# The first layer's output product: two blocks of 256 features side by side and then whole blocks, in place of two blocks of 512

## The chip, the cores and the metric

The kernel runs on one core of one Trainium2 chip. The time is that of the device, in microseconds (us), from one launch; where several runs are given, their median. The profile is of one execution of its own.

## What is computed

Three layers over one sequence of 256 tokens with 2,048 features in f32: the two of the first block (pooling and sparse attention; attention in a window), then a layer with three branches and an MLP, then a final norm. The first layer, cut to what matters here:

```python
def even_layer(x, norm_g, w_in, pool_w, pool_scale, q_gain, k_gain, w_out, rel_bias):
    h = rms_norm(x, norm_g) @ w_in
    ...
    py = jnp.einsum('btgc,gcd->btgd', pooled, pool_w) * pool_scale
    py = jax.nn.silu(p_gate) * py                    # 1024 features
    o = dsa_attention(q, k, dv, iq, ik, iw, rel_bias, topk)
    dy = jax.nn.silu(d_gate) * o                     # 1024 features
    return x + jnp.concatenate([py, dy], axis=-1) @ w_out    # 2048 x 2048
```

The next layer starts with `rms_norm(x, norm_g) @ w_in` on the result.

## The kernel before, in words

**Layout.** Activations lie with features on the 128 partitions: X holds 16 tiles of 128 features by 256 tokens. A product `h @ w` is made in f32 precision from two parts of each operand, a high part and what is left over, both read as fp32r: high by high, high weight by low activation, low weight by high activation. H2 and G2 hold the two parts of an activation tile side by side, so that one matmul of 512 columns multiplies a high weight by both; the low weight takes one of 256 columns.

**The stream of weights.** All weights come in 784 subs of 128 partitions by 1,024 columns (512 KB), in the order in which they are used. SP loads them into the eight slots of RAW, in order, each when `subs_used` says that its slot is free. ACT makes the high part (L861, into one of the four slots of WH, when `highs_used` says that TensorE is done with the sub four before), DVE the low part (L1236, over RAW), TensorE uses both. ACT and DVE run four subs ahead of TensorE in their written order. A sub of an output product holds four tiles of the contraction (k) by 256 features, or in the paired form two tiles by 512 features.

**Blocks.** `gemm` makes one block of 256 features in one half of GP (PSUM): it takes the high parts of its four subs (L471, 32 matmuls of 512 columns) and then their low parts (L480, 32 of 256 columns). With `tiles` or `ready` it does so sub by sub. The two halves of GP take turns, so `open_block` waits until the block before the last has been freed (`psum_free`). `gemms(1, G2)` is four such blocks.

**The first layer's output product** is the last step of the layer. Its activations are in G2: the pool product's eight tiles (0 to 7, made in two halves from P0 and P1, the two subs before it) and attention's eight tiles (8 to 15). DVE counts them in `gl_ready`: 1 and 2 are attention's tiles 8 to 11 (a half of the tokens each), 3 the first half of 12 to 15, 4 the pool's tiles 0 to 3, 5 its tiles 4 to 7, 6 the rest of 12 to 15. `L1_OUT_TILES` puts the tiles in the order 8 to 11, 0 to 3, 4 to 7, 12 to 15. `gemm_pair` then makes two blocks of 512 features, each a whole half of GP, side by side: six subs of the first, six of the second, two of the first, two of the second, each sub as 24 matmuls of 256 columns (`three`, L428 to L430). Its waits are

```python
                        if b == 0 and j % 2 == 0:
                            pe.wait_ge(gl_ready, waits[j // 2])
```

with `waits` = (2, 4, 5, 6). Four blocks of 256 features follow.

**The other queues in this phase.** Each engine has its part of `tick1(n)`, the attention's work cut into steps; ticks 80 and 81 lie in the pool product, 82 and on in the output product, and the last step that does anything is 84. On ACT and DVE, `paired_residual_blocks` writes out the order: 14 splits, each with a tick, the sum of the first block to X (`add_wide_residual`, L1318), then splits, sums and the parts of the next layer's H2 (`h_hi` on ACT, L905; `h_lo` on DVE, L1303) in turn; single blocks are added by `add_residual` (L1325, L1326). POOL squares X for the next norm in groups of four tiles, each when `psum_free` says so.

In `weight_stream` the host lays the subs out in the order of use; `paired` gives the order of `gemm_pair`.

## Time and profile before

| | us |
|---|---|
| median of 3 runs | 2302.56 (2301.32 to 2302.81) |
| the profiled execution's own time | 2302.94 |
| its span, first to last instruction | 2301.1 |
| TensorE busy | 2288.4 |
| DVE busy | 1504.5 |
| ACT busy | 1190.0 |
| POOL busy | 116.8 |

The span is what lies between the first and the last instruction of the profiled execution; the rest of its time is around it. Busy time is the sum over an engine's instructions without overlaps. The mean granted clock of TensorE is 0.998 of full speed.

### The profile page before, as it was taken

What the parts mean: (1) busy time and instruction counts of PE and PEld (TensorE: products, weight loads), DVE (VectorE), ACT (ScalarE), POOL (GpSimd) and SP (SyncE); (2) the same over time, 40 slices, a digit from 0 to 9 for tenths busy, and PEclk for the clock granted to TensorE, in tenths of its full rate; (3) what the DMA queues carried; (4) which work ended last, traced back from release to release, by engine and by line L of the source; (5) the groups of instructions that cost most, each with busy time, mean ns of one, the idle gap of its engine ahead of it and who ended that gap; (6) DMA issues with size and microseconds to landing.
All of it is one profiled execution on the core that took longest, in us unless ns stands there. A gap on an engine that the chain in (4) does not pass through costs nothing.

```text
span 2301.1 us, 34871 instructions
## 1 busy us (share of the span) xinstructions
PE 2288.4 (99%) x12716; PEld 1964.1 (85%) x12716; DVE 1504.5 (65%) x1791; ACT 1190.0 (52%) x1608; POOL 116.8 (5%) x95
## 2 busy tenths in 40 slices
PE   9999999999999999999999999999999999999998
PEld 8888898887898888898888888888888888888887
DVE  8678868776768555789655555577655655655655
ACT  6446844577864445557544444444544544543543
POOL 0004012000012000000000000012000000000000
PEclk9999999999999999999999999999999999999999
DMA  7555545444546555455766665555565565555564
GB/s 252 177 173 175 176 169 187 166 166 164 173 151 220 187 184 166 164 196 186 251 193 195 193 192 192 184 173 206 182 199 182 183 210 187 188 201 176 194 203 140
DMA packets 117523, 429.00 MB, mean 186 GB/s; under 512 B 13391, under 2 KB 13671, under 8 KB 116888
## 3 DMA queue, kind: packets, MB, share of 16 engines
q1 hardware_dynamic: 114048, 415.29, 53.4%
q0 software_dynamic: 2688, 11.62, 1.5%
q8 instruction: 88, 1.44, 0.2%
q10 hardware_dynamic: 664, 0.36, 0.1%
q14 instruction: 35, 0.29, 0.0%
HBM read 425.04 MB, written 2.18 MB: 186 GB/s over the span
## 4 chain that ended last, share of the span: by engine, by line
PE 98%; ACT 1%; DVE 1%; issue 0%; DVEq 0%; POOL 0%; ACTq 0%; POOLq 0%
PE GP L471 36%; PE GP L497 34%; PE GP L480 19%; PE GP L428 1%; PE GP L429 1%; PE GP L430 1%; PE PT L586 1%; PE LOG L607 1%; PE OP L627 1%; ACT WH L861 0%; PE OP L649 0%; PE LOG L668 0%; PE OP L436 0%; ACT L L967 0%; PE PT L436 0%
## 5 line engine op out<-in xcount | busy, mean ns | idle before, releaser
L1236 DVE TENSOR_TENSOR WL<-RAW,WH 128x1024 fp32r<-128x1024 f32 x784 | 967.5, 1255 | 478.1 <-ACT WH L861 474.7
L861 ACT ACTIVATE WH<-RAW 128x1024 fp32r<-128x1024 f32 x784 | 816.6, 1056 | 630.1 <-PE GP L497 386.1
L471 PE MATMUL GP<-H,WH 128*128 128x512 f32 x3168 | 748.0, 392 | 0.0
L471 PEld LDWEIGHTS GP<-H,WH 128*128 128x128 f32 x3168 | 587.3, 188 | 126.8 <-issue 7.3
L480 PEld LDWEIGHTS GP<-H,WL 128*128 128x128 f32 x3168 | 394.1, 192 | 15.0 <-issue 6.6
L480 PE MATMUL GP<-H,WL 128*128 128x256 f32 x3168 | 404.6, 284 | 0.0
L497 PE MATMUL GP<-WH,G 128*128 128x512 f32 x1280 | 316.9, 389 | 0.0
L497 PEld LDWEIGHTS GP<-WH,G 128*128 128x128 f32 x1280 | 240.0, 188 | 49.7
L497 PE MATMUL GP<-WH,H 128*128 128x512 f32 x896 | 222.3, 390 | 0.0
L497 PEld LDWEIGHTS GP<-WH,H 128*128 128x128 f32 x896 | 167.6, 188 | 34.5
L497 PE MATMUL GP<-WL,G 128*128 128x512 f32 x640 | 171.7, 389 | 0.0
L1267 DVE TENSOR_TENSOR S<-GP,LO 128x512 f32<-128x512 f32 (+1 forms) x97 | 66.9, 690 | 134.6 <-ACT LO L885 134.1
L885 ACT ACTIVATE LO<-GP 128x512 f32<-128x512 f32 x99 | 58.8, 594 | 183.9 <-PE GP L480 182.7
L497 PEld LDWEIGHTS GP<-WL,G 128*128 128x128 f32 x640 | 120.1, 188 | 24.9
L471 PE MATMUL GP<-G,WH 128*128 128x512 f32 x512 | 119.8, 390 | 0.0
L497 PE MATMUL GP<-WL,H 128*128 128x512 f32 x448 | 119.8, 389 | 0.0
L471 PEld LDWEIGHTS GP<-G,WH 128*128 128x128 f32 x512 | 95.0, 188 | 19.0
L497 PEld LDWEIGHTS GP<-WL,H 128*128 128x128 f32 x448 | 84.1, 188 | 17.5
L428 PE MATMUL GP<-G,WH 128*128 128x256 f32 x272 | 77.9, 286 | 0.0
L429 PE MATMUL GP<-G,WH 128*128 128x256 f32 x272 | 76.9, 283 | 0.0
L430 PE MATMUL GP<-G,WL 128*128 128x256 f32 x272 | 76.9, 283 | 0.0
L905 ACT ACTIVATE H<-X,small 128x256 fp32r<-128x256 f32 x64 | 28.2, 500 | 72.0 <-DVE X L1326 66.2
(255 smaller groups left out, 1550.1 us busy)
## 6 DMA issues: line engine op xcount, KB each, us to landing
RAW<-w_dram SPq DMA_DIRECT2D x784, 512.0 KB, 4.3
B<-bias_rows POOLq DMA_DIRECT2D x14, 512.0 KB, 5.4
GATE_B<-gates_dram POOLq DMA_DIRECT2D x3, 1024.0 KB, 7.7
X<-x_dram SPq DMA_DIRECT2D x4, 512.0 KB, 7.8
y_dram<-Y SPq DMA_DIRECT2D x4, 512.0 KB, 2.9
GAIN<-final_dram POOLq DMA_DIRECT2D x1, 1024.0 KB, 6.5
ONEHOT<-onehot_dram ACTq DMA_DIRECT2D x1, 148.5 KB
small<-small_dram ACTq DMA_DIRECT2D x1, 90.0 KB, 9.2
```

The costliest lines, as they stand in the source:

```text
L428: pe.matmul(o, wh, r2[:, 0, :], start=start, stop=False, skip_group_check=True)
L429: high = pe.matmul(o, wh, r2[:, 1, :], start=False, stop=False, skip_group_check=True)
L430: return high, pe.matmul(o, wl, r2[:, 0, :], start=False, stop=stop, skip_group_check=True)
L471: mm = pe.matmul(ps[:, n], wh[:, k, n * P:(n + 1) * P], R2[:, k0 + 4 * j + k], start=(j == 0 and k == 0), stop=False, skip_group_check=True)
L480: mm = pe.matmul(ps[:, n, 1, :], wl[:, k, n * P:(n + 1) * P], R2[:, k0 + 4 * j + k, 0, :], start=False, stop=(4 * j + k == nkt - 1), skip_ ...
L497: return pe.matmul(ps[:, h], R2[:, k0 + 2 * j + k, part, h * P:(h + 1) * P], w[:, k], start=start, stop=stop, skip_group_check=True)
L586: mm = pe.transpose(PT[:, b, :], ap, ident[:, :])
L861: act.activation(WH[:, slot], RAW[:, full], ACT.Copy).then_inc(hi_ready, 1)
L885: act.activation(LO[:, :, :], halves_of(blk.base - 1)[:, :, 1, :], ACT.Copy).then_inc(lo_taken, 1)
L905: act.activation(HH[:, bass.ds(t0 + k, 1), :], X[:, bass.ds(t0 + k, 1), :], ACT.Copy, scale=small[:, bass.ds(t0 + (SMALL[gain] + k), 1)]). ...
L1236: dve.tensor_tensor(WL[:, low], RAW[:, low], WH[:, sub.base % AHEAD].bitcast(F32), ALU.subtract)\
L1267: return dve.tensor_tensor(dst, halves_of(blk.base - 1)[:, :, 0, :], LO[:, :, :], ALU.add)
```

## The change

- TensorE: `gemm_two` in place of `gemm_pair`. It makes two blocks of 256 features side by side, in `gemm`'s form: three subs of the first block (the high parts of the three, then the low parts), three of the second, one of the first, one of the second. Before the high part of each sub of the first block it waits on `gl_ready` for 2, 4, 5 and 6. Ticks come after the high parts and after the low parts of each group, eight in all. Two whole blocks by `gemm` follow, with the tiles in `L1_OUT_TILES`' order, and then the four as before.
- ACT and DVE: `two_residual_blocks` in place of `paired_residual_blocks`, with 8 splits and ticks before the first sum. Sums are of two tiles each.
- POOL: the first group of squares waits for two blocks of the phase where it waited for one wide one.
- Host: the subs of this product are cut and ordered for it (`two_first`). The amount of weights is the same.
- `L1_BLOCKS` counts eight blocks for the product in place of six.

```diff
--- before.py
+++ after.py
@@ -65,7 +65,7 @@
 
 
 L1_PROJ = 1 + 20
-L1_BLOCKS = L1_PROJ + 2 + 2 + 4
+L1_BLOCKS = L1_PROJ + 2 + 8
 L2_BLOCKS = L1_BLOCKS + 18 + 2 + 4
 L3_BLOCKS = L2_BLOCKS + 30
 MIX_BLOCKS = L3_BLOCKS + 24
@@ -451,7 +451,7 @@
                 blk.add()
                 return blk.base - 1
 
-            def gemm(R2, nkt=NT, k0=0, ready=None, tiles=None, tick=None, after={}):
+            def gemm(R2, nkt=NT, k0=0, ready=None, tiles=None, tick=None, after={}, order=range(NT)):
 
 
 
@@ -468,7 +468,7 @@
                             if tiles is not None:
                                 pe.wait_ge(hl_ready, tiles + 4 * j + k + 1)
                             for n in range(2):
-                                mm = pe.matmul(ps[:, n], wh[:, k, n * P:(n + 1) * P], R2[:, k0 + 4 * j + k],
+                                mm = pe.matmul(ps[:, n], wh[:, k, n * P:(n + 1) * P], R2[:, k0 + order[4 * j + k]],
                                                start=(j == 0 and k == 0), stop=False, skip_group_check=True)
                         mm.then_inc(highs_used, 1)
                         if tick and j % 2:
@@ -478,7 +478,7 @@
                         for k in range(4):
                             for n in range(2):
                                 mm = pe.matmul(ps[:, n, 1, :], wl[:, k, n * P:(n + 1) * P],
-                                               R2[:, k0 + 4 * j + k, 0, :], start=False,
+                                               R2[:, k0 + order[4 * j + k], 0, :], start=False,
                                                stop=(4 * j + k == nkt - 1), skip_group_check=True)
                         mm.then_inc(subs_used, 1)
                         sub.add()
@@ -538,6 +538,37 @@
                                 mm.then_inc(subs_used, 1)
                         if h == 0:
                             mm.then_inc(half_done, 1)
+
+            def gemm_two(R2, tiles, waits, tick):
+
+
+                places, n = [], 0
+                for b, group in ((0, range(3)), (1, range(3)), (0, (3,)), (1, (3,))):
+                    if group[0] == 0:
+                        places.append(halves_of(open_block()))
+                    ps = places[b]
+                    for i, j in enumerate(group):
+                        if b == 0:
+                            pe.wait_ge(gl_ready, waits[j])
+                        pe.wait_ge(hi_ready, sub.value + i + 1)
+                        wh = WH[:, (sub.base + i) % AHEAD].rearrange("p (k n) -> p k n", k=4)
+                        for k in range(4):
+                            for m in range(2):
+                                mm = pe.matmul(ps[:, m], wh[:, k, m * P:(m + 1) * P], R2[:, tiles[4 * j + k]],
+                                               start=(j == 0 and k == 0), stop=False, skip_group_check=True)
+                        mm.then_inc(highs_used, 1)
+                    tick(n)
+                    for j in group:
+                        wl = WL[:, take_sub()[1]].rearrange("p (k n) -> p k n", k=4)
+                        for k in range(4):
+                            for m in range(2):
+                                mm = pe.matmul(ps[:, m, 1, :], wl[:, k, m * P:(m + 1) * P],
+                                               R2[:, tiles[4 * j + k], 0, :], start=False,
+                                               stop=(j == 3 and k == 3), skip_group_check=True)
+                        mm.then_inc(subs_used, 1)
+                        sub.add()
+                    tick(n + 1)
+                    n += 2
 
             def gemm_pair(R2, tiles, waits, tick):
 
@@ -722,7 +753,9 @@
                 sub.add()
                 tick1(L1_POOL + half)
 
-            gemm_pair(G2, L1_OUT_TILES, (2, 4, 5, 6), lambda n: tick1(L1_POOL + 2 + n))
+            gemm_two(G2, L1_OUT_TILES, (2, 4, 5, 6), lambda n: tick1(L1_POOL + 2 + n))
+            for _ in range(2):
+                gemm(G2, order=L1_OUT_TILES)
             gemms(1, G2)
 
 
@@ -904,6 +937,21 @@
                 for k in range(n):
                     act.activation(HH[:, bass.ds(t0 + k, 1), :], X[:, bass.ds(t0 + k, 1), :], ACT.Copy,
                                    scale=small[:, bass.ds(t0 + (SMALL[gain] + k), 1)]).then_inc(hh_ready, 1)
+
+            def two_residual_blocks(gain, tick):
+
+                splits(8, tick)
+                for t0, subs, more in ((0, 7, 1), (2, 1, 3)):
+                    used.add(subs)
+                    blk.add()
+                    h_hi(gain, t0, 2, (psum_free, blk.value))
+                    splits(more)
+                used.add(4)
+                blk.add()
+                h_hi(gain, 4, 2, (psum_free, blk.value))
+                for t0 in range(6, NT, 2):
+                    wide_splits(4)
+                    h_hi(gain, t0, 2, (psum_free, blk.value))
 
             def paired_residual_blocks(gain, tick):
 
@@ -1045,7 +1093,7 @@
                 act.wait_ge(psum_free, blk.value)
                 act.activation(GH[:, 4 * half:4 * half + 4, :], S[:, 24 + 4 * half:28 + 4 * half, :], ACT.Copy)\
                    .then_inc(gh_ready, 1)
-            paired_residual_blocks("g_odd", lambda j: tick1(L1_POOL + 2 + j))
+            two_residual_blocks("g_odd", lambda j: tick1(L1_POOL + 2 + j))
 
 
             block_splits()
@@ -1318,9 +1366,9 @@
                     ins = dve.tensor_tensor(X[:, s, :], ps[:, k:k + 2], X[:, s, :], ALU.add)
                 ins.then_inc(psum_free, 1)
 
-            def add_residual(t0):
-
-                block_done(4)
+            def add_residual(t0, subs=4):
+
+                block_done(subs)
                 ps, s = halves_of(blk.base - 1), bass.ds(t0, 2)
                 step(dve.tensor_tensor(X[:, s, :], ps[:, :, 0, :], X[:, s, :], ALU.add))
                 dve.tensor_tensor(X[:, s, :], ps[:, :, 1, :], X[:, s, :], ALU.add).then_inc(psum_free, 1)
@@ -1335,6 +1383,22 @@
                     if half is not None and h == 0:
                         ins.then_inc(half, 1)
                 ins.then_inc(psum_free, 1)
+
+            def two_residual_blocks(gain, tick):
+
+                for j in range(8):
+                    tick(j)
+                    splits(1)
+                add_residual(0, 7)
+                h_lo(gain, 0, 2)
+                add_residual(2, 1)
+                splits(1)
+                h_lo(gain, 2, 2)
+                for t0 in range(4, NT, 2):
+                    splits(2 if t0 == 4 else 3)
+                    add_residual(t0)
+                    splits(1)
+                    h_lo(gain, t0, 2)
 
             def paired_residual_blocks(gain, tick):
 
@@ -1535,7 +1599,7 @@
                 splits(1, lambda j: tick1(L1_POOL + half))
                 t = slice(4 * half, 4 * half + 4)
                 g_lo(GL[:, t, :], S[:, 24 + 4 * half:28 + 4 * half, :], GH[:, t, :])
-            paired_residual_blocks("g_odd", lambda j: tick1(L1_POOL + 2 + j))
+            two_residual_blocks("g_odd", lambda j: tick1(L1_POOL + 2 + j))
 
 
             splits(4)
@@ -1881,7 +1945,7 @@
                     load_biases(DSA, (2, 3))
             pool.sem_inc(once["pooled"], 1)
             load_biases(SWA, (0, 1))
-            squares(1, lambda j: (psum_free, L1_BLOCKS - (5, 4, 2, 0)[j]))
+            squares(1, lambda j: (psum_free, L1_BLOCKS - (6, 4, 2, 0)[j]))
             load_biases(SWA, range(2, 8))
             squares(2, lambda j: (psum_free, L2_BLOCKS - (5, 4, 2, 0)[j]))
             load_biases(MOBA, (0, 1))
@@ -1937,6 +2001,11 @@
     return subs[order]
 
 
+def two_first(subs):
+
+    return subs[[0, 1, 2, 4, 5, 6, 3, 7, *range(8, 16)]]
+
+
 def weight_stream(a):
 
     f = {n: np.asarray(v, np.float32)[0] for n, v in a.items() if np.ndim(v) > 2}
@@ -1947,7 +2016,7 @@
     subs += [blocks(w, r(at, 1024)) for at in (4224, 2048, 0, 3200, 1024)]
     pw = f["even_pool_w"].reshape(2, 2, 2, P, 256)
     subs += [pw.transpose(0, 3, 1, 2, 4).reshape(2, P, SUB), 
-             paired(blocks(f["even_w_out"], r(0, 2 * BLK), BLK, L1_OUT_TILES)),
+             two_first(blocks(f["even_w_out"], r(0, 2 * BLK), 256, L1_OUT_TILES)),
              blocks(f["even_w_out"], r(2 * BLK, 2 * BLK))]
     w = f["odd_w_in"]
     subs += [blocks(w, r(2048, 512))]
```

## Rows read from the trace of the kernel before

**Rows 1.** The page: busy time (share of the span), and the chain that ended last by engine.

```profile
PE 2288.4 (99%) x12716; PEld 1964.1 (85%) x12716; DVE 1504.5 (65%) x1791; ACT 1190.0 (52%) x1608; POOL 116.8 (5%) x95
...
PE 98%; ACT 1%; DVE 1%; issue 0%; DVEq 0%; POOL 0%; ACTq 0%; POOLq 0%
```

**Rows 2.** Waits of TensorE, whole run: us in total, times, longest us.

```profile
PE OP L649 <- POOLq L1851: 1.5, 1, 1.5
```

**Rows 3.** Timeline of TensorE: start us, us, engine, line, operation.

```profile
286.74 0.38 PE L428 MATMUL GP<-G,WH 128*128 128x256 f32 x1
...
332.79 0.28 PE L430 MATMUL GP<-G,WL 128*128 128x256 f32 x1
```

**Rows 4.** Timeline of TensorE, the blocks of 256 features that follow, merged.

```profile
332.91 7.44 PE L471 MATMUL GP<-G,WH 128*128 128x512 f32 x32
340.19 4.00 PE L480 MATMUL GP<-G,WL 128*128 128x256 f32 x32
344.02 7.44 PE L471 MATMUL GP<-G,WH 128*128 128x512 f32 x32
```

**Rows 5.** Timeline of DVE, 284 to 297 us.

```profile
285.66 0.68 DVE L1311 TENSOR_TENSOR G<-TF,G 128x512 fp32r<-128x512 f32 x1
287.69 1.23 DVE L1311 TENSOR_TENSOR G<-S,G 128x1024 fp32r<-128x1024 f32 x1 [1.34 <-ACT G L1046]
288.83 1.65 DVE L1532 SCALAR_TENSOR_TENSOR S<-GP,small,S 128x256 f32<-128x256 f32 x4
...
291.61 1.23 DVE L1311 TENSOR_TENSOR G<-S,G 128x1024 fp32r<-128x1024 f32 x1
...
295.63 0.68 DVE L1311 TENSOR_TENSOR G<-TF,G 128x512 fp32r<-128x512 f32 x1
```

**Rows 6.** Timeline of ACT, the whole phase.

```profile
290.52 1.06 ACT L1046 ACTIVATE G<-S 128x1024 fp32r<-128x1024 f32 x1 [1.92 <-DVE S L1532]
...
336.81 1.06 ACT L861 ACTIVATE WH<-RAW 128x1024 fp32r<-128x1024 f32 x1 [0.75 <-PE GP L471]
...
371.97 1.06 ACT L861 ACTIVATE WH<-RAW 128x1024 fp32r<-128x1024 f32 x1 [0.75 <-PE GP L471]
```

**Rows 7.** Timeline of DVE, splits and sums.

```profile
328.65 1.23 DVE L1236 TENSOR_TENSOR WL<-RAW,WH 128x1024 fp32r<-128x1024 f32 x1 [1.93 <-ACT WH L861]
...
346.52 1.21 DVE L1236 TENSOR_TENSOR WL<-RAW,WH 128x1024 fp32r<-128x1024 f32 x1
347.66 0.68 DVE L1325 TENSOR_TENSOR X<-GP,X 128x512 f32<-128x512 f32 x1
348.37 0.69 DVE L1326 TENSOR_TENSOR X<-GP,X 128x512 f32<-128x512 f32 x1
...
373.06 1.23 DVE L1236 TENSOR_TENSOR WL<-RAW,WH 128x1024 fp32r<-128x1024 f32 x1 [0.59 <-ACT WH L861]
```

**Rows 8.** Waits of SP, 276 to 390 us: total, times, longest.

```profile
SPq L411 <- PE GP L480: 55.1, 22, 9.9
```

**Rows 9.** Busy time by stretch, with TensorE's granted clock (PEclk).

```profile
core 0: us, PE busy (x) PEld busy (x) DVE busy (x) ACT busy (x) POOL busy (x), PEclk, DMA share, GB/s
130.39:132.36 1.97, 1.97 (x66) 1.95 (x65) 1.94 (x5) 0.00 (x0) 0.00 (x0) 1.00 0.88 256
...
133.70:136.80 3.10, 3.10 (x13) 2.71 (x12) 0.81 (x2) 0.60 (x1) 0.00 (x0) 0.50 0.67 225
```

**Rows 10.** Timeline of TensorE there, and one of four later bursts.

```profile
130.39 2.03 PE L436 MATMUL LOG<-pair,SQ 128*64 128x2 f32 x64
132.36 2.87 PE L480 MATMUL GP<-H,WL 128*128 128x256 f32 x16
135.02 8.36 PE L471 MATMUL GP<-H,WH 128*128 128x512 f32 x32
143.22 4.00 PE L480 MATMUL GP<-H,WL 128*128 128x256 f32 x32
...
433.70 1.10 PE L436 MATMUL PT<-pair,SQ 128*64 128x2 f32 x32
```

## The prediction

> **What bounds the kernel now.** I read the page first: the span, the busy shares and the chain that ended last [rows 1]. TensorE works in 2288.4 of 2301.1 us and makes up 98% of the chain, so the time is TensorE's time: what it issues, how far apart, and where it stands still. The list of waits says how little it stands still [rows 2]: the longest single wait on another engine in the whole run is 1.5 us, and that one is the start. So an edit of 1 us in TensorE's stream shows in the whole, and so does a wait of 1 us that it does not have now. The rest was read from the timeline of the stretch that is edited, engine by engine. I number the subs (blocks of 1,024 weight columns per partition) of the output product s = 0 to 31. In `gemm_pair` s = 0 to 15 lie in the two wide blocks, and four blocks of 256 features follow.
>
> TensorE starts s = 0 at 286.74 and the first whole block of 256 features at 332.91 [rows 3]: 46.17 us for 384 matmuls, or 0.120 each, which is also the step between the last one (332.79) and the next block (332.91) [rows 3, 4]. There is no room for a wait: 384 x 0.120 = 46.1.
>
> **The instructions.** The new form gives a sub 8 matmuls of 512 columns and 8 of 256 in place of 24 of 256. The blocks that do so now [rows 4] show both prices: 32 of 512 columns take 340.19 - 332.91 = 7.28 us (0.2275 each) and 32 of 256 columns 344.02 - 340.19 = 3.83 (0.1197). A block of four subs is 11.11, a sub 2.778 against 2.886 now. Sixteen subs are 44.44. The two blocks side by side change four times from highs to lows in eight subs, whole blocks twice; the two more are not costed beyond rounding the sum up to 44.5. Against 46.17 that is **1.65 us less**. The Trainium skill, TensorE: Matmul & The Clock Gate, section Back-to-back issue gap, has 2.5 ns beyond the streaming for each matmul whatever its length; by that rule (an estimate) dropping one of three matmuls in each of 128 triples would give 0.3 us in place of 1.65. The rows hold more per matmul than the page and decide.
>
> Everything else only matters if TensorE has to wait, so I lay its new order on the times of DVE and ACT.
>
> **The first wait: the tiles of G.** The highs of s = 0 need two counts of `gl_ready`, those of s = 1 four, those of s = 2 five, those of s = 6 six. Now s = 2 is the first sub that needs four and s = 4 the first that needs five. All highs of a group now run before its lows, so s = 1 asks after 1.82 us (8 x 0.2275) and s = 2 after 3.64. DVE's rows give the counts [rows 5]: the third at 285.66 + 0.68, the fourth (first half of the pool product) ends at 287.69 + 1.23 = 288.92, the fifth (second half) at 291.61 + 1.23 = 292.84, the sixth at 296.31. The fifth can't come earlier: its chain is DVE's four operations on the second half's sums (288.83), ACT's copy (290.52) and a weight split between the two in DVE's queue [rows 5, 6], and nothing in it waits for TensorE past the pool product, which is untouched. After such a wait the first matmul comes about 0.15 late, since its weights are no longer loaded ahead. So s = 1 starts at 289.07 in place of 288.56, and s = 2 at 292.99 in place of 290.38: **2.6 us** in all, 0.5 and then 2.1. It replaces nothing, for before s = 4 starts near 298.3, 5 us after the fifth count. From there TensorE does its three lows and s = 3 to 5. The sixth count is there at 296.3 and s = 6 begins near 306.0, so the last attention tiles cost nothing, though they are now wanted six subs earlier. TensorE's own attention work has its last tick, 81, before s = 0, so ticks 82 to 89 add nothing to its queue. ACT and DVE keep the same operations in ticks 82 to 84.
>
> **The second wait: the free PSUM block.** The third block opens when the first has been added to X. Block 0 is done at the end of s = 6, block 1 at the end of s = 7, one sub later, where before the distance was two. DVE does the add only after `splits` of s = 4 to 11 (ACT and DVE run four subs ahead), and the split of s = 11 waits on ACT for the high part of s = 7, because WH has four slots. So the add is tied to s = 7, not to s = 6. Let H be the end of the highs of s = 7. ACT starts 0.26 later (a split at 336.81, behind the highs of two subs that end at 332.91 + 3.64 = 336.55), DVE 1.09 after ACT (373.06 against 371.97) [rows 4, 6, 7]. The add follows a split by 1.14, its second half starts 0.72 later and lasts 0.69 (346.52, 347.66, 348.37) [rows 7]. The block is free at H + 0.26 + 1.09 + 1.14 + 0.72 + 0.69 = H + 3.90, and the first matmul comes at H + 4.05. TensorE wants it after the lows of s = 7, at H + 0.96: **3.1 us**. Before, the same chain (the split at 328.65, then the add) hung on s = 13 and had two subs, 5.8 us, of cover [rows 7]; now one sub covers it, and only from its highs on. In time: s = 2 at 292.99, 18.7 us of work to the end of s = 7 at 311.6, the third block at 314.7. There its four high parts are ready, so it runs on without a wait; ACT and DVE then have a whole block of 11.1 us for the four splits and two sums that sit between. The steady blocks after that are those of before (11.11 apart) [rows 4]. POOL's squares now start after two blocks, near 318, beside DVE's splits. If they slow DVE, that costs nothing until a block's add is late by most of a block: it is wanted 11.1 us after that block's end and takes 1.4.
>
> Weights do not run short. SP issues as many transfers as before, now up to three in a row, since a group's slots come free together. It is SP that waits for TensorE to free slots, 22 times and up to 9.9 us in this stretch [rows 8], and with eight slots s = 8 to 10 are asked for near 296 to 298 and wanted from 303 on.
>
> Without the clock the sum is -1.65 + 2.6 + 3.1 = **+4.05 us**, so 2306.6.
>
> **The clock.** The granted clock is 2.4 GHz for nearly the whole span, but not quite [rows 9]: after 64 matmuls of two columns each (130.39 to 132.36, 1.97 us in which TensorE streamed almost nothing) the clock was at half, 1.2 GHz, from 133.7 to 136.8 and a little on either side. The price is in TensorE's rows [rows 10]: 16 matmuls of 256 columns took 135.02 - 132.36 = 2.66 in place of 1.92, and 32 of 512 took 143.22 - 135.02 = 8.20 in place of 7.28, **1.66 us** in all. Four later bursts of 32 such matmuls, 1.10 us each, did not bring it down [rows 10]. The new waits are 2.1 us (with 0.5 just before) and 3.1 us, as long as the stretch that did or longer. Bounds: nothing for either, or 1.66 for each, 0 to 3.3. I take one fall, more likely at the 3.1 us wait. The Trainium skill, TensorE: Matmul & The Clock Gate, section Why this matters for your kernels, warns of idle gaps between matmul bursts for this reason; the trace agrees that a short lull can do it. Its first part says that the moment of a transition varies from run to run, which no row here shows.
>
> The sum: -1.65 + 2.6 + 3.1 + 1.66 = +5.7. The profiled execution's own time, 2302.94, lies 0.4 above the median, 2302.56, and its span 1.8 below itself; differences go over one to one. 2302.56 + 5.7 = **2308.3**.
>
> **The rivals.**
> - *Both waits, but the clock stays up* (not slower by the bound): 2306.6. For it: four lulls of 1.1 us left it alone, and each wait stands between dense matmuls. Against it: 1.97 us sufficed once. The place is the two waits, the price of a fall 1.66; it decides, since +4.05 lies under 0.2% (4.6 us) and +5.7 over it. Chance 0.2.
> - *Both waits bring the clock down*: +7.4, 2309.9. For it the 2.1 us wait has a 0.5 us one just before. Chance 0.2.
> - *One wait is covered*, say because the add comes ahead of the last split: the 3.1 us and its fall are gone, which leaves 2303.5, or 2305.2 with a fall at the first. Against it: DVE's order is written out. Chance 0.08.
> - *The change gives its instruction saving and no wait*: 2300.9. It would need the fifth count before 290.4, 2.4 us earlier than its row. Chance 0.05.
> - *Forecast*: both waits, one fall. Chance 0.47.
>
> **How the numbers follow.** A difference under 0.2%, 4.6 us, is about what a measurement can't tell from none. Slower takes the forecast and the two falls, less a little for sizes 1 us too large, 0.64; same takes the rival with no fall and most of the covered wait, 0.29; faster 0.07. The range goes from 2304.6 (both waits a third shorter, so 1.9 us less, and no fall; the covered wait with its fall lies in it) to 2310.5 (two falls and half a microsecond on top).
>
> **What would show it.** Step by step in the changed kernel: whole blocks of 11.11 us after the first two; a wait of TensorE of about 0.4 and one of about 2 us on DVE's G tiles, before the highs of s = 1 and 2, near 289 and 291; one of about 3 us on DVE's X near 312; the third block's first matmul near 314.7, 21.7 us after that of s = 2; a granted clock of 0.5 for some microseconds behind the second. The phase from s = 0 to the first of the last four blocks takes 46.17 + 4 to 6 us. I am wrong if the fifth count comes earlier than 292.8, if DVE adds block 0 before the split of s = 11, or if the clock falls twice or not at all.

## The result, and the profile after

The changed kernel takes 2308.74 us in the median of 13 runs (2305.25 to 2310.37), the kernel before 2302.56 (13 runs, 2301.15 to 2303.30). The ratio, which is estimated from all runs and is not quite that of the medians, is 1.0025, with a 95% interval of 1.0017 to 1.0032: 0.25% slower. The profiled execution has a time of 2308.18 and a span of 2306.4, 5.2 and 5.3 us above those of before. Three single runs of this document lie far above all others (3242 in experiment 8, 2792 and 10993 of the kernel before beside experiments 9 and 10), and no ratio uses them.

The timeline of TensorE in the changed kernel, merged, with what ended a wait in brackets (L557 and L565 are the high and low parts of `gemm_two`, L471 and L480 those of `gemm`):

```profile
286.35 4.34 PE L557 MATMUL GP<-G,WH 128*128 128x512 f32 x16
292.49 3.02 PE L557 MATMUL GP<-G,WH 128*128 128x512 f32 x8 [1.80 <-DVE G L1359]
295.32 3.71 PE L565 MATMUL GP<-G,WL 128*128 128x256 f32 x24
298.87 5.63 PE L557 MATMUL GP<-G,WH 128*128 128x512 f32 x24
...
311.84 1.11 PE L565 MATMUL GP<-G,WL 128*128 128x256 f32 x8
315.79 7.57 PE L471 MATMUL GP<-G,WH 128*128 128x512 f32 x32 [2.83 <-DVE X L1374]
323.19 4.00 PE L480 MATMUL GP<-G,WL 128*128 128x256 f32 x32
327.02 7.44 PE L471 MATMUL GP<-G,WH 128*128 128x512 f32 x32
334.30 4.00 PE L480 MATMUL GP<-G,WL 128*128 128x256 f32 x32
338.13 7.22 PE L471 MATMUL GP<-G,WH 128*128 128x512 f32 x31
```

The reader is to see two holes, neither of which is there before [rows 3, 4]. The brackets give the idle time without the tail of the matmul before. Counted from start to start, s = 2 begins 6.14 us after s = 0 where 16 matmuls of 512 columns need 3.64: **2.50 us**. It comes in two parts. The list of waits of TensorE's weight loads (total, times, longest) has

```profile
PEld GP L557 <- DVE G L1359: 2.8, 2, 2.2
```

The fourth count of `gl_ready` ends at 288.52, and s = 1 begins at 288.57 where it would ask at 286.35 + 1.82 = 288.17: 0.4 us. It then keeps s = 2 waiting from 290.39 to 292.49: 2.1 us. The third block begins at 315.79, and s = 7 ends at 311.84 + 0.96 = 312.80: **2.99 us**. From s = 0 to the last four blocks it is now 338.13 - 286.35 = 51.78 us against 46.17.

DVE's rows show whom TensorE waited for. The first two are the fourth and the fifth count of `gl_ready`, which end at 288.52 and 292.43. The last four are the last two splits before the sum, and the sum:

```profile
287.29 1.23 DVE L1359 TENSOR_TENSOR G<-S,G 128x1024 fp32r<-128x1024 f32 x1 [1.34 <-ACT G L1094]
...
291.21 1.22 DVE L1359 TENSOR_TENSOR G<-S,G 128x1024 fp32r<-128x1024 f32 x1
...
310.39 1.23 DVE L1284 TENSOR_TENSOR WL<-RAW,WH 128x1024 fp32r<-128x1024 f32 x1 [3.49 <-ACT WH L894]
313.18 1.23 DVE L1284 TENSOR_TENSOR WL<-RAW,WH 128x1024 fp32r<-128x1024 f32 x1 [1.57 <-ACT WH L894]
314.32 0.68 DVE L1373 TENSOR_TENSOR X<-GP,X 128x512 f32<-128x512 f32 x1
315.04 0.69 DVE L1374 TENSOR_TENSOR X<-GP,X 128x512 f32<-128x512 f32 x1
```

DVE stands idle for 1.57 us before the split of s = 11 while the sum of a block that was complete by 310.2 (its last matmuls, the lows of s = 6, start at 309.05 and take 1.11) is queued behind it.

The granted clock of TensorE (1.00 is full speed, 0.50 half), in three stretches (the burst of small matmuls, the first wait, the second wait) and in the 3 us that follow the first wait. The columns are the length, then the busy time of TensorE, its weight loads, DVE, ACT and POOL, then TensorE's granted clock, the share of DMA and its GB/s:

```profile
131.00:139.00 8.00, 8.00 (x69) 7.14 (x67) 3.95 (x14) 1.89 (x3) 0.00 (x0) 0.79 0.78 241
290.00:299.00 9.00, 7.20 (x36) 6.08 (x36) 7.14 (x8) 5.12 (x6) 0.00 (x0) 0.81 0.07 18
312.00:321.00 9.00, 6.17 (x32) 5.06 (x31) 6.61 (x9) 4.86 (x7) 2.24 (x2) 1.00 0.40 122
...
294.00:297.00 3.00, 3.00 (x13) 2.67 (x12) 2.22 (x4) 1.69 (x2) 0.00 (x0) 0.52 0.00 0
```

It fell behind the burst, as before [rows 9], and again behind the first wait, but not behind the second. The price of the new fall: the highs of s = 2 take 295.32 - 292.49 = 2.83 in place of 1.82, the three lows 3.55 in place of 2.87, **1.69 us**. Some 0.14 of it is not the clock's, for with the wait filled, the same highs take 1.96 at full clock (experiment 4). What is left of 51.78 after 2.50, 2.99 and 1.69 is 44.60 us of instructions, **1.57 us less** than before. So the phase's +5.61 is the sum -1.57 + 2.50 + 2.99 + 1.69. The whole run shows 5.2 to 5.3 because TensorE reaches s = 0 0.39 us earlier in this execution than in that of before (286.35 against 286.74).

### The profile page after: what moved, and what is told of

Same layout as the page of the kernel before. It is cut to its first block, busy times and chain, and to the rows that moved or that the text cites. A ratio compares the mean times of both kernels' runs of the same rounds, so it can differ in the third digit from the quotient of the medians.

```text
span 2306.4 us, 34621 instructions
## 1 busy us (share of the span) xinstructions
PE 2289.0 (99%) x12588; PEld 1958.4 (85%) x12588; DVE 1507.4 (65%) x1795; ACT 1190.5 (52%) x1608; POOL 116.5 (5%) x95
## 4 chain that ended last, share of the span: by engine, by line
PE 97%; ACT 1%; DVE 1%; issue 0%; DVEq 0%; POOL 0%; ACTq 0%; POOLq 0%
PE GP L471 37%; PE GP L497 34%; PE GP L480 19%; PE PT L617 1%; PE LOG L638 1%; PE GP L428 1%; PE GP L429 1%; PE GP L430 1%; PE OP L658 1%; PE GP L557 1%; ACT WH L894 0%; PE OP L680 0%; PE GP L565 0%; PE LOG L699 0%; PE OP L436 0%
## 5 line engine op out<-in xcount | busy, mean ns | idle before, releaser
L471 PE MATMUL GP<-H,WH 128*128 128x512 f32 x3168 | 747.9, 392 | 0.0
L471 PEld LDWEIGHTS GP<-H,WH 128*128 128x128 f32 x3168 | 587.3, 188 | 126.6 <-issue 7.3
L480 PEld LDWEIGHTS GP<-H,WL 128*128 128x128 f32 x3168 | 394.2, 192 | 15.0 <-issue 6.6
L480 PE MATMUL GP<-H,WL 128*128 128x256 f32 x3168 | 404.7, 284 | 0.0
L471 PE MATMUL GP<-G,WH 128*128 128x512 f32 x576 | 134.8, 390 | 2.8 <-DVE X L1374 2.8
L471 PEld LDWEIGHTS GP<-G,WH 128*128 128x128 f32 x576 | 106.8, 188 | 24.4 <-DVE X L1374 3.0
L480 PEld LDWEIGHTS GP<-G,WL 128*128 128x128 f32 x576 | 71.9, 192 | 1.7
L480 PE MATMUL GP<-G,WL 128*128 128x256 f32 x576 | 72.4, 283 | 0.0
L1359 DVE TENSOR_TENSOR G<-S,G 128x512 f32 (+3 forms) x35 | 26.9, 769 | 48.8 <-ACT S L1226 46.8
```

The lines of the kernel that those rows point to most:

```text
L471: mm = pe.matmul(ps[:, n], wh[:, k, n * P:(n + 1) * P], R2[:, k0 + order[4 * j + k]], start=(j == 0 and k == 0), stop=False, skip_group_ch ...
L480: mm = pe.matmul(ps[:, n, 1, :], wl[:, k, n * P:(n + 1) * P], R2[:, k0 + order[4 * j + k], 0, :], start=False, stop=(4 * j + k == nkt - 1) ...
L1359: dve.tensor_tensor(dst, src, hi.bitcast(F32), ALU.subtract).then_inc(gl_ready, 1)
```

## The experiments

In each but the seventh the starting point is the changed kernel; the seventh starts from the kernel before. Every run's time was kept, so they can also be read by levels: the lowest group of each kernel, and groups some 1.65 us apart above it. The changed kernel was not run again beside the experiments; the kernel before was, and the ratios are to it.

**1. DVE's order alone: block 0 is added one split earlier.**

```diff
-                for j in range(8):
+                for j in range(7):
                     tick(j)
                     splits(1)
                 add_residual(0, 7)
+                tick(7)
+                splits(1)
                 h_lo(gain, 0, 2)
```

> One line of DVE's order moved: block 0 is added to X after the split of s = 10, before tick 7 and the split of s = 11. Theory (the second wait comes from the add being queued behind the split of s = 11): the 3.0 us wait of TensorE before the third block disappears, the first wait (2.5 us in all) stays. The lowest runs of the changed kernel, 2305.3 to 2305.7, are those without a fall of the clock; they should become 2302.3 to 2302.7, and with one or two falls 2304 and 2305.6; median 2304 to 2305. Rival (the block's own sum is too slow for one sub of cover): the add starts earlier but a wait of 1 us or more stays before the third block, and the median is 2306 or more.

2304.55 us in the median of 11 runs (2302.45 to 2306.07), ratio to before 1.0011 (1.0002 to 1.0020). TensorE in the same place:

```profile
310.94 1.11 PE L565 MATMUL GP<-G,WL 128*128 128x256 f32 x8
312.10 7.55 PE L471 MATMUL GP<-G,WH 128*128 128x512 f32 x32
```

The third block begins 0.2 us after the second ends (311.90), so 2.8 of the 3.0 us are gone, from the kernel's lowest run too (2305.25 to 2302.45). The sum was late because of what stood ahead of it, not because of its own length. The first wait stays: the list of waits still shows 2.8 us of TensorE's weight loads behind L1359.

**2. TensorE's groups and the order of the subs alone.** The pool's tiles are wanted later.

```diff
-                for b, group in ((0, range(3)), (1, range(3)), (0, (3,)), (1, (3,))):
+                for b, group in ((0, (0,)), (1, (0,)), (0, (1, 2)), (1, (1, 2)), (0, (3,)), (1, (3,))):
...
-    return subs[[0, 1, 2, 4, 5, 6, 3, 7, *range(8, 16)]]
+    return subs[[0, 4, 1, 2, 5, 6, 3, 7, *range(8, 16)]]
```

> TensorE's groups and the subs' order alone: one sub of block 0, one of block 1, two of block 0, two of block 1, one and one. The pool's tiles are wanted at s = 2 and 3 (5.6 and some 7.5 us after the start) in place of s = 1 and 2. Theory: both parts of the first wait go, 2.6 us, the 3.0 us wait before the third block stays; lowest runs 2302.7 to 2303.1, one fall 2304.5, two 2306; median 2304.5 to 2306. Rival (the pool's tiles are not what the first wait is about, or the wait moves to ACT's high parts as each group now has fewer subs): TensorE waits at least 1 us on ACT's WH in the first 12 us, and the lowest run is above 2304.5.

2307.20 us (10 runs, 2305.74 to 2307.63), ratio 1.0020 (1.0010 to 1.0029). The median was expected at 2304.5 to 2306 and the lowest run at 2302.7 to 2303.1; the lowest run is over 2.6 us above that. Its timeline:

```profile
288.78 1.11 PE L565 MATMUL GP<-G,WL 128*128 128x256 f32 x8
290.62 2.11 PE L557 MATMUL GP<-G,WH 128*128 128x512 f32 x8 [0.73 <-DVE S L1596]
...
313.23 9.18 PE L471 MATMUL GP<-G,WH 128*128 128x512 f32 x32 [2.83 <-DVE X L1374]
```

The waits on the tiles of G are gone, as both theories need, and the wait before the third block stayed. But 0.88 us of a wait nobody had named took the place of the first: the second block now opens at s = 1, and the half of PSUM that it takes still holds the pool product's second half, which L1596 reads. My rival had looked for it at WH; it was at `psum_free`. Another 1.6 us is the clock: the block behind the second wait took 322.25 - 313.23 = 9.02 us for its 32 matmuls, against 7.40 behind the same wait at full clock. That this kernel shows no run without such a fall is read from the levels: its profiled run, at 2307.25, had two (below), so one without any would be near 2304, and none of ten came under 2305.74. The mean granted clock on record agrees: it is 0.998 or 0.997 in all ten, and 0.999 in the lowest group of every other kernel.

**3. Both edits.**

> Both edits together. Theory (the cost is the two waits and their falls, under which the shorter instruction stream pays as costed): no wait of TensorE on DVE from s = 0 to the fourth block, s = 0 to the third block in 22.3 us, s = 0 to the last four blocks in 44.5 to 44.6 us against 46.2 before; lowest run 2299.6 to 2300.0, median 0.9 to 2.4 us under that of before. Rival (the two effects are not separate: with less waiting the splits run out): a new wait on WH or WL takes at least 1 us, and the time is that of before or above.

2301.50 us (11 runs, 2301.18 to 2303.36), ratio 1.0001 (0.9992 to 1.0010): the time of before. From s = 0 to the last four blocks it is 331.54 - 285.57 = 45.97 us, and the waits there are those of the two experiments, 0.9 and 0.2 us:

```profile
PEld GP L557 <- DVE S L1598: 0.9, 1, 0.9
...
PEld GP L471 <- DVE X L1374: 0.2, 1, 0.2
```

The edits add: the lowest run is 4.1 us under that of the changed kernel. But the phase of 44.5 to 44.6 us and the lowest run of 2299.6 to 2300.0 that were expected did not come, since the new wait eats most of the shorter stream's gain. Without the two waits the phase has 44.9 us of instructions, and 0.2 of that is the slower first group behind each of them (the highs of s = 1 take 1.95 us, those of the third block 7.39 where a running stream has 1.84 and 7.28). How often the form changes from highs to lows does not explain it: this order changes six times, that of experiment 8 seven times, in 44.66 us.

**4. The waits kept, and filled.** The fillers are matmuls that multiply a ready tile of G by itself into a free bank of PSUM.

```diff
+            def filler(n):
+                pe.wait_ge(log_free, BEFORE[SWA][1])
+                for _ in range(n):
+                    pe.matmul(LOG[:, 0, :], G2[:, 8, 0, 0:P], G2[:, 8], start=True, stop=True, skip_group_check=True)
...
                         if b == 0:
+                            if j == 2:
+                                filler(8)
                             pe.wait_ge(gl_ready, waits[j])
...
+            filler(12)
             for _ in range(2):
                 gemm(G2, order=L1_OUT_TILES)
```

> The changed kernel with its waits kept, and matmuls of 512 columns of no use put ahead of each: 8 before the wait of s = 2 (1.82 us), 12 before the third block (2.73 us). They write a bank that is free. Theory (the falls behind the waits are what lifts the changed kernel from 2305.4 to 2307, 2308.7 and 2310.4): the clock falls in this phase in no run, and the times are 2305.3 to 2305.7 or, with the fall behind the burst of small matmuls at 130 us, 2307.0; the median at 2305.3 to 2307.1, 1.7 us or more below the changed kernel's. Rival (the runs' levels come from elsewhere): runs at 2308.7 stay the most frequent.

2305.91 us (11 runs, 2305.51 to 2307.58), ratio 1.0020 (1.0011 to 1.0029). TensorE does 20 more matmuls of 512 columns, and the median is 4.2 us above that of before beside it, where the changed kernel's was 6.2 above its own. The groups of run times say it more plainly: 9 of the changed kernel's 13 runs lie at 2308.2 or above, and none of these 11.

```profile
289.58 1.99 PE L545 MATMUL LOG<-G 128*128 128x512 f32 x8
291.53 2.11 PE L564 MATMUL GP<-G,WH 128*128 128x512 f32 x8
293.49 3.03 PE L572 MATMUL GP<-G,WL 128*128 128x256 f32 x24
...
310.28 2.91 PE L545 MATMUL LOG<-G 128*128 128x512 f32 x12
313.28 7.55 PE L471 MATMUL GP<-G,WH 128*128 128x512 f32 x32
```

The highs of s = 2 take 1.96 us here against 2.83 behind the empty wait. The third block still comes 3.0 us late (313.28 against 310.28). The lowest run is within 0.3 us of the changed kernel's (2305.51 against 2305.25), so the waits' own price is the same and only the falls went.

**5 and 6. One filler each**, the first wait's and the second's.

> The changed kernel with useless matmuls ahead of the first wait alone (8 of 512 columns before s = 2). Where the clock does not fall at all the time is 2305.5, as with both waits filled; each fall adds 1.66. Theory (each wait can bring the clock down by itself): falls behind the second wait remain, none near 294 us; the median is 2307 to 2307.5. Rival (the first wait, broken in two with only 1.8 us of work between, is the one that costs the falls, and the second lies in dense work): median 2305.5 to 2306, like both filled.

> The changed kernel with 12 useless matmuls ahead of the third block alone. Theory (each wait can bring the clock down by itself): falls behind the first wait remain, near 294 us, none near 316; median 2307 to 2307.5. Rival (the longer wait is the one that costs the falls): median 2305.5 to 2306.

2307.13 us (11 runs, 2305.50 to 2310.01) with the first wait filled, 2307.15 (11 runs, 2305.55 to 2308.74) with the second; both ratios 1.0023 (1.0014 to 1.0032). Either wait can bring the clock down by itself, as the two profiles show, and the two rivals fall. The same two stretches of the profile as above, first with the first wait filled, then with the second:

```profile
290.00:299.00 9.00, 9.00 (x52) 7.57 (x51) 6.14 (x7) 4.72 (x7) 0.00 (x0) 1.00 0.33 105
312.00:321.00 9.00, 7.66 (x27) 6.23 (x28) 6.43 (x9) 4.25 (x7) 4.22 (x3) 0.81 0.15 52
```

```profile
290.00:299.00 9.00, 7.22 (x35) 5.99 (x34) 7.70 (x9) 5.12 (x6) 0.00 (x0) 0.81 0.00 0
312.00:321.00 9.00, 8.91 (x43) 7.22 (x42) 6.23 (x9) 4.42 (x7) 1.66 (x2) 1.00 0.37 136
```

One run of experiment 5, 2310.01, lies where three falls would put it, and with the first wait filled only two of the three known places are left. What made it slow is open.

**7. The kernel before, its burst of small matmuls cut in two.**

```diff
-                if n == L1_QUERIES + 2:
-                    pe.wait_ge(once["q1_squared"], 1)
-                    pe.wait_ge(idx_free, 12)
-                    for qt in range(2):
-                        for t in range(HALF):
+                if n in (L1_QUERIES + 2, L1_QUERIES + 3):
+                    qt = n - L1_QUERIES - 2
+                    if qt == 0:
+                        pe.wait_ge(once["q1_squared"], 1)
+                        pe.wait_ge(idx_free, 12)
+                    for t in range(HALF):
...
```

> The kernel before with its burst of 64 matmuls of two columns cut into two of 32, at two ticks that follow each other (half of the tokens each), with the low parts of two subs between them. Nothing is added. Theory (the two levels of the kernel before, 2301.5 and 2303.1, are without and with the fall of the clock behind this burst): all runs at 2301.2 to 2301.8. Rival (the levels come from elsewhere): a third to a half of the runs stay near 2303.1.

2301.88 us (11 runs, 2301.55 to 2302.61), ratio 1.0001 (0.9992 to 1.0010). The timeline there, and the clock:

```profile
130.45 1.10 PE L436 MATMUL LOG<-pair,SQ 128*64 128x2 f32 x32
131.48 2.17 PE L480 MATMUL GP<-H,WL 128*128 128x256 f32 x16
133.57 1.10 PE L436 MATMUL LOG<-pair,SQ 128*64 128x2 f32 x32
```

```profile
131.00:139.00 8.00, 8.00 (x87) 7.08 (x84) 5.57 (x19) 2.26 (x4) 0.00 (x0) 1.00 0.73 256
```

The group near 2303.1 is gone, in which 5 of the 33 runs of before beside it lie. The runs fill 2301.55 to 2302.61 rather than the 2301.2 to 2301.8 of the theory: the lowest is 0.5 above the lowest of before. No more than 5 in 33 of before fell here, and at that rate 11 runs without a fall would come by luck about once in six times (an estimate, (28/33)^11), so this experiment alone does not show that the cut removes the fall; experiment 9 does. The cut costs about as much as it saves; why the runs spread to 2302.6 was not followed up.

**8. An order without waits.**

```diff
-                for b, group in ((0, range(3)), (1, range(3)), (0, (3,)), (1, (3,))):
+                for b, group in ((0, (0,)), (0, (1,)), (1, (0, 1)), (0, (2,)), (0, (3,)), (1, (2,)), (1, (3,))):
...
-                for t0, subs, more in ((0, 7, 1), (2, 1, 3)):
+                for t0, subs, more in ((0, 6, 1), (2, 2, 3)):
...
-                for j in range(8):
+                for j in range(6):
                     tick(j)
                     splits(1)
-                add_residual(0, 7)
+                add_residual(0, 6)
+                for j in range(6, 8):
+                    tick(j)
+                    splits(1)
                 h_lo(gain, 0, 2)
-                add_residual(2, 1)
+                add_residual(2, 2)
...
-    return subs[[0, 1, 2, 4, 5, 6, 3, 7, *range(8, 16)]]
+    return subs[[0, 1, 4, 5, 2, 3, 6, 7, *range(8, 16)]]
```

> The change in an order in which none of its waits should arise: two subs of block 0, one after the other, two of block 1, then one, one, one and one, so block 1 opens 5.6 us after the start (the pool product's second block is free 3.8 us after it), the pool's second four tiles are wanted at 11 us, and block 0 is complete two subs before the third block opens; DVE adds it after the split of s = 9. Theory (the shorter stream is worth 1.65 us and everything else in the phase's time was waiting): s = 0 to the last four blocks takes 44.5 to 44.7 us, no wait of TensorE over 0.2 us, lowest runs 2299.6 to 2300.2, median 1.3 to 1.9 us under that of before. Rival (a wait moves on once more, to the splits or to the second block's sum): 45.5 us or more and no difference from before.

2301.43 us in the median of 11 runs; ten of them lie in two groups, four from 2299.85 to 2300.11 and six from 2301.20 to 2302.18. Ratio 0.9996 (0.9986 to 1.0005), which takes in no change. The lowest runs are where they were expected; the median, expected 1.3 to 1.9 us under that of before, is 0.2 under it, for six of ten runs lie in the upper group and only 5 of the 33 of before beside them. The phase itself is clear:

```profile
286.76 2.11 PE L557 MATMUL GP<-G,WH 128*128 128x512 f32 x8
...
309.19 7.44 PE L471 MATMUL GP<-G,WH 128*128 128x512 f32 x32
...
331.42 7.44 PE L471 MATMUL GP<-G,WH 128*128 128x512 f32 x32
```

44.66 us against 46.17, with no wait of TensorE on another engine. That is the shorter stream's gain by itself, **1.51 us**.

**9 and 10. That order with the burst cut as in 7, and that order again**, side by side on one chip.

> The order without waits together with the burst of small matmuls cut in two. Theory (the parts add up): the phase of 44.7 us gives 1.5 us, and with no lull over 1.1 us left the clock falls in no run; cutting the burst costs about 0.3 us; all runs at 2300.0 to 2300.8, in one level, the median 1.3 to 2.3 us under that of before and steadier. Rival (the gains overlap, or falls come back elsewhere): two levels again, or a median within 1 us of that of before.

> The order without waits again, beside the last one on one chip, since its first comparison was unclear: its interval took in no change. Theory: two levels, 2299.9 and 2301.5, each 1.6 us under the two of before, and a median 1.3 to 1.9 us lower. Rival (the phase's 1.5 us is given back later in the run): the lowest runs of both kernels are the same within 0.3 us.

The ninth: 2300.40 us (12 runs, 2300.03 to 2300.64), ratio 0.9991 (0.9983 to 1.0000). The tenth: 2300.26 (12 runs, 2299.95 to 2301.98), ratio 0.9993 (0.9985 to 1.0002). The median of before beside them was 2301.89. In its levels the tenth repeats the eighth: seven runs from 2299.95 to 2300.31 and five from 2301.23 to 2301.98, the lowest 1.2 us under the lowest of before (2301.13). The ninth has one level, 0.6 us wide, and its highest run is lower than the highest of any other kernel tried. None of its 12 runs shows a fall, where 8 of 21 of before and 5 of 12 of the tenth beside it do by their groups: here the cut burst is what removes it. Both intervals reach to no change or just past it, so what is shown for the whole kernel is a gain of some 1.5 us at the edge of what the comparison resolves, and steadier times.

**The levels and the clock, all runs together.** The profiled execution of each kernel is one of its timed runs. Its stretches of the clock say where it fell (burst, first wait, second wait), and its time says in which group it lies:

| kernel | profiled run, us | falls seen | its runs by group (count) |
|---|---|---|---|
| changed | 2308.18 | burst, first | 2305.3 to 2305.7 (3), 2307.1 (1), 2308.2 to 2309.0 (8), 2310.4 (1) |
| 1 | 2304.47 | first | 2302.5 to 2302.9 (2), 2304.2 to 2304.6 (5), 2305.8 to 2306.1 (4) |
| 2 | 2307.25 | burst, second | 2305.7 to 2305.9 (4), 2307.2 to 2307.6 (6) |
| 3 | 2301.59 | none | 2301.2 to 2301.6 (7), 2302.7 to 2303.4 (4) |
| 4 | 2305.69 | none | 2305.5 to 2306.0 (7), 2307.1 to 2307.6 (4) |
| 5 | 2307.13 | second | 2305.5 to 2305.7 (3), 2306.6 to 2307.2 (5), 2308.5 to 2308.8 (2), 2310.0 (1) |
| 6 | 2308.74 | burst, first | 2305.6 to 2305.9 (2), 2306.8 to 2307.5 (6), 2308.2 to 2308.7 (3) |
| 7 (from before) | 2301.73 | none | 2301.6 to 2302.6 (11) |
| 8 | 2301.47 | burst | 2299.9 to 2300.1 (4), 2301.2 to 2302.2 (6) |
| 9 | 2300.35 | none | 2300.0 to 2300.6 (12) |
| 10 | 2301.23 | burst | 2300.0 to 2300.3 (7), 2301.2 to 2302.0 (5) |

In each the group is the one that the number of falls asks for; for 2 the group without a fall is empty, and its place, near 2304, is worked out. The groups give the number of falls of a run, not their places. The kernel before has two groups in its 13 runs beside the changed one, 2301.2 to 2301.7 (6) and 2302.6 to 2303.3 (7). Its profiled run, with a fall [rows 9], lies in the upper. Over all its runs in this document 30 of 99 lie there.

## Why the prediction was right

The time, 2308.74 against 2308.3 in a range of 2304.6 to 2310.5, came out by the terms of the sum. The terms are those of the two profiles; the medians lie 6.18 us apart and the profiled executions 5.24, for that of the changed kernel lies 0.56 below its median and that of before 0.38 above its own.

| term | predicted | changed kernel's profile | by itself |
|---|---|---|---|
| instructions | -1.65 | -1.57 | -1.51 (experiment 8) |
| first wait | +2.6 | +2.50 | |
| second wait | +3.1 | +2.99 | 2.8 gone by moving one line (1) |
| clock | +1.66, one fall | +1.69, one fall | 9 of 13 runs at 2308.2 or above, none of 11 with fillers (4) |
| sum | +5.7 | +5.61 | |

**The instructions.** The step from rows held within 0.16 us (46.17 - 44.5 is 1.67, not 1.65), and the rule for the gap between matmuls in the Trainium skill (TensorE: Matmul & The Clock Gate, Back-to-back issue gap), by which 0.3 us would be saved, did not: experiment 8 has nothing but the instructions in the phase and gains 1.51. What the prediction leaves out is that the section gives the gap of 2.5 ns for an isolated matmul, and about 131 ns per matmul of 512 columns for a sustained stream of weight loads and matmuls. The rows here have 227.5 [rows 4], so neither figure holds for this stream.

**The first wait** was on the named operation, in the two parts forecast (0.4 and 2.1 us). By the clock of the span the fifth count came at 292.43, earlier than the 292.8 that was to prove the prediction wrong; but s = 0 also started 0.39 earlier, and from its start to the count it is 6.08 us against 6.10. The step stands, and the sign should have been given from the start of s = 0. That the wait ends at a fixed time, whatever TensorE does in it, is shown by experiment 4: s = 2 starts 6.15 us after s = 0 with the fillers and 6.14 without. The 0.15 us by which the first matmul was to come late had no row behind it: the runs have 0.06 us from the end of DVE's operation to the matmul (292.43 to 292.49, 315.73 to 315.79), and 0.12 more in the group that follows. Its last part, that the attention tiles cost nothing at s = 6, shows in there being no wait at all between s = 3 and s = 7.

**The second wait** hung on the split of s = 11, as said. Experiment 1 is the proof: the sum's place in DVE's queue, not the sum. DVE is slower while POOL squares, which the prediction allowed for (the split at 319.08 takes 1.71 us in place of 1.23), and it cost nothing: the fourth and the fifth block begin 11.11 us apart (327.02 and 338.13).

**The clock** was right in the number of falls and wrong in their place. The step "one fall, more likely at the 3.1 us wait" took the longer lull for the likelier cause. The profiled run fell behind the shorter one. Experiments 5 and 6 have the same median, so each wait can do it, and by about the same amount. That one new fall would be the usual case was a choice among three with a chance of 0.47, and in part luck. The groups show a spread of counts: eight of 13 runs lie where two falls put them, which is the burst's and one new one in the profiled run and not known for the others; the changed kernel had none in 3 of 13 runs (the rival at 2306.6 comes out at 2305.5 there, being one fall below a median of before that holds one itself) and three in one. It was luck too that the median of before, the base of the sum, lies in the upper of its two groups. Beside the experiments it lies in the lower, at 2301.6 to 2301.9.

**Missed altogether**, and not needed for this time: the half of PSUM that the second block of `gemm_two` takes. At s = 3 it has long been freed. The first cure for the first wait ran into it (2 and 3).

What stays open is why a given run falls at a given wait. Every run of experiment 2 had at least one fall by the groups, the profiled one behind its second wait, and the burst alone, which fell in 30 of 99 runs of before, can hardly account for ten of ten; the changed kernel with the same wait had none in 3 of 13.

## What to carry to other kernels

Where one engine is busy 99% of the time, an edit to its instruction stream is paid or unpaid by the waits it uncovers: here 1.5 us of gain stood against 5.5 us of waits, each on an operation that was early before by 5 us or by two subs. Before regrouping such a stream, write down for each wait in it the time at which it will be asked and the time at which it is answered, and look at what is queued ahead of the answer on its engine; a sum behind a split that needs the next block is as late as that block. A wait of 2 to 3 us on TensorE costs more than itself, for half-clock work behind it added 1.4 to 1.7 us for each fall, and at least one new fall came in at least 9 of 13 runs of the kernel with both waits.

## What the runs showed of the hardware

- The granted clock fell to half behind a lull of 2.0 us of two-column matmuls (0.50 in [rows 9]) and behind waits of 2.1 us (0.52 from 294.00 to 297.00) and 3.0 us (0.57 from 314.00 to 318.00 in experiment 2), in some runs and not in others of the same kernel. With shorter lulls, or with work in them, even useless, it did not: no fall in 12 runs of experiment 9, whose longest lull past the 1.5 us at its start is a wait of 1.1 us, or a burst of 1.1 us with a wait of 0.2 ahead of it; and in experiment 4, with 20 more matmuls, no profiled fall and no run of 11 above 2307.6. A fall cost 1.66 us behind the burst of before, 1.55 behind the first wait (1.69 less the 0.14 of any wait) and 1.4 and 1.6 behind the second (experiments 5 and 2). The Trainium skill, TensorE: Matmul & The Clock Gate, says in its first part that the moment of a transition varies from run to run. The groups of run times, 1.65 us apart, show something further: whether there is a fall at all varies too.
- The spread of this kernel's times, 2 us, is mostly that: the one burst at 130 us, down or not. A difference of 1.5 us between two kernels can be the luck of how many runs fell, which the median alone doesn't tell and the lowest group does.
- After a wait, the first group of 32 matmuls of 512 columns took 7.40 us against 7.28 in a running stream, 0.12 more. That this is a weight load that is no longer ahead fits, but no run separates it.
